# A ten-stage transformer on one core: another order for tables, weight splits and turned blocks at the beginning and at stage boundaries

### What does this kernel compute?

```python
def first_block(x, ...):
    for l in range(2):
        h = rms_norm(x, attn_norm[l])
        proj = h @ w_in[l]                    # then four attentions: mix
        ...
        x = x + mix @ w_o[l]
        h = rms_norm(x, ffn_norm[l])
        x = x + (silu(h @ w_gate[l]) * (h @ w_up[l])) @ w_down[l]
    return rms_norm(x, final_norm)

def second_block(x, ...):
    for i in range(2):
        x = x + 0.5 * swiglu(rms_norm_2(x, norm_gains[i, 0]), ffn_w_gate_up[i, 0], ffn_w_down[i, 0])
        h = rms_norm_2(x, norm_gains[i, 1])
        x = x + (stick_breaking_attention(h, ...) if i == 0 else sliding_window_attention(h, ...))
        x = x + 0.5 * swiglu(rms_norm_2(x, norm_gains[i, 2]), ffn_w_gate_up[i, 1], ffn_w_down[i, 1])
    return x
```

### What does the change do?

At the beginning: TensorE runs 18 transposes of the identity before its first real work and 6 after the first four turned chunks. ScalarE runs one small `Square` ahead of the first turned chunk. The four splits of the first weight tile stand between the first four turned chunks, on ScalarE and on VectorE, instead of behind them. The tables for the attention biases are loaded ahead of weight tile 2 instead of behind tile 3, the other constants and the small up-projections later, and the product that builds the bias table stands one project step earlier. GpSimd takes the rows for the near mask ahead of the first norm. In attention 0 and 1 both halves of the split of the third tile come behind the late turned chunks.

At stage boundaries: six stages turn their chunks into banks 2, 3, 4, 5, 6, 7, 2, 3 in place of 2, 3, 4, 5 twice. For `f2`, `sb` and `sw` VectorE takes the lower parts of the late turned chunks ahead of the split of the second weight tile. Between `f1` and `f2` the second half of the gains of the final norm comes ahead of that split too, and the final norm itself behind it.

```diff
+        AFTER_DOWN = [2, 3, 4, 5, 6, 7, 2, 3]
+        TURNS_FIRST = ("sb", "sw", "f2")
...
-             1: Turned("h1", x, x_ready("f0"), [2, 3, 4, 5], gains_at=G_ATTN + KC, cols=cols),
+             1: Turned("h1", x, x_ready("f0"), AFTER_DOWN, gains_at=G_ATTN + KC, cols=cols),
...
             load_weights(1)
-            e.dma_start(const[:, P:CW], i["constants"][:, P:CW]).then_inc(*d_const.inc("const"))
-            load_up(0)
+            e.dma_start(t5_const, i["table_constants"]).then_inc(*d_t5_in.inc("const"))
+            e.dma_start(t5_rows, i["t5_table"]).then_inc(*d_t5_in.inc("t5"))
+            e.dma_start(na_rows, i["na_rpb"].rearrange("l h r c -> (l h r) c")).then_inc(*d_na_in.inc("na"))
...
                 load_weights(n)
+                if n == 2:
+                    e.dma_start(const[:, P:CW], i["constants"][:, P:CW]).then_inc(*d_const.inc("const"))
                 if n == 3:
-                    e.dma_start(t5_const, i["table_constants"]).then_inc(*d_t5_in.inc("const"))
-                    e.dma_start(t5_rows, i["t5_table"]).then_inc(*d_t5_in.inc("t5"))
-                    e.dma_start(na_rows, i["na_rpb"].rearrange("l h r c -> (l h r) c")).then_inc(*d_na_in.inc("na"))
-                if n == 4:
+                    load_up(0)
                     w.wait_ge(v_t5, "line")
...
+            def keep_busy(n):
+                w.wait_ge(d_ident, "ident")
+                for _ in range(n):
+                    e.transpose(ps[:, 6, 0:P], ident, ident)
...
-                        if l == 0 and at == 2:
+                        if l == 0 and at == 1:
                             first_tables()
...
-            w.wait_ge(d_ident, "ident")
+            keep_busy(18)
             w.wait_ge(d_gains, G_MLAKV)
...
             for n in range(4):
                 turn(T[0], n)
+            keep_busy(6)
...
         def scalar_program(e, w):
+            def first_split(k):
+                w.wait_ge(d_chunk[k], 0)
+                e.activation(weights(w_hi, 0)[:, k], weights(raw, 0)[:, k], ACT.Copy).then_inc(*hi_split.inc((0, k)))
...
-                split(tile_ + 2, half_)
+                if m in (0, 1) and (g, n) == (0, 0):
+                    if half_:
+                        split(tile_ + 2, 0)
+                        split(tile_ + 2, 1)
+                else:
+                    split(tile_ + 2, half_)
...
+            w.wait_ge(d_ident, "ident")
+            squares[0] = (squared, "table")
+            e.activation(junk[:, 0:1], ident[:, 0:1], ACT.Square).then_inc(*squared.inc("table"))
             for n in range(4):
                 turn(T[0], n)
-            split(0)
+                first_split(n)
             split(1)
...
         def vector_program(e, w):
             def turns_rest(t_):
-                if t_.name == "hf2":
-                    turn(t_, 3)
-                    times_gains(1)
                 for n in range(4, KC):
                     turn(t_, n)
-                if t_.name == "hf2":
-                    w.wait_ge(rstd, "final")
...
+            def final_norm():
+                w.wait_ge(rstd, "final")
...
                 if turns_late(m, g, n, half_):
                     turns_rest(t_)
+                    if m in TURNS_FIRST:
+                        split(tile_ + 1)
...
                     if g == 0:
-                        for n in range(NEXT_EARLY[f"f{k}"], 3 if k == 2 else 4):
+                        for n in range(NEXT_EARLY[f"f{k}"], 4):
                             turn(t_, n)
+                        if k == 2:
+                            turns_rest(t_)
+                            split(ups[0][1])
                     split(ups[g][0] + 2)
                     if g == 0:
-                        turns_rest(t_)
+                        if k == 2:
+                            final_norm()
+                        else:
+                            turns_rest(t_)
...
                 add_to_x(stage, 1, 1, (used, downs[NFG - 1]), scale_of[k][:, 1:2])
-                split(downs[NFG - 1] + 2)
+                if k == 1:
+                    times_gains(1)
+                if NEXT[stage] and NEXT[stage][0] not in TURNS_FIRST:
+                    split(downs[NFG - 1] + 2)
...
         def pool_program(e, w):
...
             def first_layer():
                 if l:
                     near_mask()
+                else:
+                    near_rows()
                 norm(T[l])
-                if l == 0:
-                    near_rows()
```

More of the change, by code:

```diff
@@ L315, in program @@
         T = {0: Turned("h0", x, lambda c: [(d_x, "x0")] if c < 4 else [(d_x_late, "x1")], [2, 3, 4, 5], gains_at=G_ATTN, cols=cols),
-             1: Turned("h1", x, x_ready("f0"), [2, 3, 4, 5], gains_at=G_ATTN + KC, cols=cols),
-             "sb": Turned("hsb", x, x_ready("f2"), [2, 3, 4, 5], gains_at=G_NORM2 + KC, cols=cols),
-             "sw": Turned("hsw", x, x_ready("f4"), [2, 3, 4, 5], gains_at=G_NORM2 + 4 * KC, cols=cols),
+             1: Turned("h1", x, x_ready("f0"), AFTER_DOWN, gains_at=G_ATTN + KC, cols=cols),
+             "sb": Turned("hsb", x, x_ready("f2"), AFTER_DOWN, gains_at=G_NORM2 + KC, cols=cols),
+             "sw": Turned("hsw", x, x_ready("f4"), AFTER_DOWN, gains_at=G_NORM2 + 4 * KC, cols=cols),
              "f0": Turned("hf0", x, x_ready(0), [4, 5, 6, 7], AFTER_OUT, G_FFN, cols),
              "f1": Turned("hf1", x, x_ready(1), [4, 5, 6, 7], AFTER_OUT, G_FFN + KC, cols),
-             "f2": Turned("hf2", final_x, lambda c: [(final_y, c // 4)], [2, 3, 4, 5], gains_at=G_NORM2, cols=cols),
+             "f2": Turned("hf2", final_x, lambda c: [(final_y, c // 4)], AFTER_DOWN, gains_at=G_NORM2, cols=cols),
              "f3": Turned("hf3", x, x_ready("sb"), [4, 5, 6, 7], gains_at=G_NORM2 + 2 * KC, cols=cols),
-             "f4": Turned("hf4", x, x_ready("f3"), [2, 3, 4, 5], gains_at=G_NORM2 + 3 * KC, cols=cols),
+             "f4": Turned("hf4", x, x_ready("f3"), AFTER_DOWN, gains_at=G_NORM2 + 3 * KC, cols=cols),
              "f5": Turned("hf5", x, x_ready("sw"), [4, 5, 6, 7], gains_at=G_NORM2 + 5 * KC, cols=cols)}
@@ L1173, in split @@
                     e.activation(hi[:, k], r[:, k], ACT.Copy).then_inc(*hi_split.inc(n if half_ else (n, 0)))
[L1174 to L1178, removed]
                     return
@@ L1510, in vector_program, with first_split @@
         def vector_program(e, w):
+            def first_split(k):
+                w.wait_ge(hi_split, (0, k))
+                e.tensor_tensor(weights(w_lo, 0)[:, k], weights(raw, 0)[:, k], weights(w_hi, 0)[:, k].bitcast(F32), ALU.subtract
+                                ).then_inc(*lo_split.inc((0, k)))
             def split(n, half_=None):
@@ L1519, in split @@
                                     ).then_inc(*lo_split.inc(n if half_ else (n, 0)))
[L1520 to L1525, removed]
                     return
@@ L1556, in turns_rest @@
             def turns_rest(t_):
-                if t_.name == "hf2":
-                    turn(t_, 3)
-                    times_gains(1)
                 for n in range(4, KC):
                     turn(t_, n)
-                if t_.name == "hf2":
-                    w.wait_ge(rstd, "final")
[L1564 to L1569, removed]
+            def final_norm():
+                w.wait_ge(rstd, "final")
+                for n in range(2):
+                    for t in range(NT):
+                        a = slice(512 * n, 512 * n + 512)
+                        w.wait_ge(final_y, n)
+                        e.tensor_scalar(x[:, t, a], final_x[:, t, a], y_r1[:, t:t + 1], None, ALU.mult
+                                        ).then_inc(*final_x_done.inc((n, t)))
             def column_half(m, g, n, half_):
@@ L2094, in vector_program @@
                 turn(T[0], n)
-            split(0)
+                first_split(n)
+            lo_split.value[0] = lo_split.value[0, 3]
             split(1)
```

### What did one profiled run look like?

The page is one execution under the profiler, slowest core; times in us unless marked ns, Lnnn a source line. Parts: engine busy times, 40 slices in busy tenths (PEclk is TensorE's granted clock), DMA queues, the critical chain, the costliest instruction groups (busy, mean ns, idle before and its releaser), DMA issues.

```text
span 1642.4 us, 25757 instructions
## 1 busy us (share of the span) xinstructions
PE 1604.1 (98%) x11109; PEld 1460.6 (89%) x11109; DVE 936.0 (57%) x1174; ACT 769.3 (47%) x993; POOL 143.4 (9%) x174
## 2 busy tenths in 40 slices
PE   7999999999999999999999999999999998899999
PEld 6888999988899998999988889999999997689998
DVE  4875555567665546554555665545655557665554
ACT  4555433355553444534446654443543345554442
POOL 2241000022310000100000000000100003510000
PEclk9999999999999999999999999999999999999999
DMA  7535555643366554555545345555565553255552
GB/s 274 150 113 168 182 181 180 202 157 110 99 203 193 180 181 157 176 180 182 188 149 175 117 140 181 189 189 186 162 197 180 181 179 103 78 180 182 189 187 84
DMA packets 205658, 274.31 MB, mean 167 GB/s; under 512 B 13940, under 2 KB 172746, under 8 KB 205546
## 3 DMA queue, kind: packets, MB, share of 16 engines
q1 hardware_dynamic: 205406, 272.64, 51.3%
q10 hardware_dynamic: 140, 0.04, 0.0%
HBM read 271.53 MB, written 1.13 MB: 166 GB/s over the span
## 4 chain that ended last, share of the span: by engine, by line
PE 91%; DVE 5%; ACT 2%; issue 1%; DMA 1%; POOL 0%; ACTq 0%; SPq 0%; DVEq 0%
PE ps L651 28%; PE ps L653 28%; PE ps L652 28%; DVE w_lo L1528 2%; PE ps L836 1%; PE ps L846 1%; DVE work L2041 1%; PE ps L866 1%; PE ps L1026 1%; DVE x L1638 1%; DVE hT_lo L1537 1%; ACT work L1443 1%; DMA work<-in_t_table 0%; PE ps L860 0%; PE ps L1043 0%
## 5 line engine op out<-in xcount | busy, mean ns | idle before, releaser
L1528 DVE TENSOR_TENSOR w_lo<-raw,w_hi 128x2048 fp32r<-128x2048 f32 (+1 forms) x203 | 464.0, 2286 | 431.4 <-ACT w_hi L1181 431.1
L651 PE MATMUL ps<-hT_hi,w_hi 128*128 128x256 f32 x2432 | 695.7, 286 | 0.4 <-DVE hT_lo L1537 0.4
L652 PE MATMUL ps<-hT_lo,w_hi 128*128 128x256 f32 x2432 | 688.6, 283 | 0.0
L653 PE MATMUL ps<-hT_hi,w_lo 128*128 128x256 f32 x2432 | 688.5, 283 | 0.0
L1181 ACT ACTIVATE w_hi<-raw 128x2048 fp32r<-128x2048 f32 (+1 forms) x203 | 387.7, 1910 | 397.1 <-PE ps L653 397.1
L651 PEld LDWEIGHTS ps<-hT_hi,w_hi 128*128 128x128 f32 x2432 | 466.4, 192 | 6.4 <-issue 2.4
L652 PEld LDWEIGHTS ps<-hT_lo,w_hi 128*128 128x128 f32 x2432 | 466.5, 192 | 3.8 <-issue 0.5
L653 PEld LDWEIGHTS ps<-hT_hi,w_lo 128*128 128x128 f32 x2432 | 466.4, 192 | 0.0
L651 PE MATMUL ps<-w_hi,ffT 128*128 128x512 f32 x576 | 229.1, 398 | 0.0
L652 PE MATMUL ps<-w_lo,ffT 128*128 128x512 f32 x576 | 227.5, 395 | 0.0
L653 PE MATMUL ps<-w_hi,ffT 128*128 128x512 f32 x576 | 227.4, 395 | 0.0
(11 more groups left out here) (192 smaller groups left out, 1266.5 us busy)
## 6 DMA issues: line engine op xcount, KB each, us to landing
raw<-in_ffn_w_gate_up SPq DMA_DIRECT2D x176, 512.0 KB, 4.7
raw<-in_ffn_w_down SPq DMA_DIRECT2D x44, 1024.0 KB, 4.9
raw<-in_w_gate SPq DMA_DIRECT2D x44, 512.0 KB, 4.0
raw<-in_w_up SPq DMA_DIRECT2D x44, 512.0 KB, 5.0
raw<-in_w_down SPq DMA_DIRECT2D x22, 1024.0 KB, 4.9
raw<-in_w_in SPq DMA_DIRECT2D x18, 1024.0 KB, 5.6
raw<-in_sb_w_in SPq DMA_DIRECT2D x12, 1024.0 KB, 5.2
raw<-in_w_o SPq DMA_DIRECT2D x16, 512.0 KB, 4.4
```

The lines of the kernel that those rows point to most:

```text
L651: e.matmul(o, a_hi, b_hi, start=start, stop=False)
L652: e.matmul(o, a_hi, b_lo, start=False, stop=False)
L653: return e.matmul(o, a_lo, b_hi, start=False, stop=stop)
L1528: e.tensor_tensor(lo, r, hi.bitcast(F32), ALU.subtract).then_inc(*lo_split.inc(n))
```

### How fast was the old version?

| what | value |
|---|---|
| time, median of 3 runs (range) | 1643.58 us (1643.34 to 1644.55) |
| profiled execution: its time, its span | 1644.24 us, 1642.4 us |
| TensorE matmul busy | 1604.1 us (98%) |
| VectorE busy, ScalarE busy | 936.0 us (57%), 769.3 us (47%) |
| GpSimd busy | 143.4 us (9%) |
| DMA, mean | 167 GB/s |
| chain that ended last: TensorE, VectorE, ScalarE | 91%, 5%, 2% |

### What was expected?

TensorE, busy for 1604.1 of 1642.4 us, was taken to bound the kernel. Savings of 8 us at the beginning and 7.5 us at the boundaries gave 1628 us, 8 times in 10 between 1623 and 1635.

### What happened to the run time?

Change in run time: -0.73%.

The changed kernel takes 1631.8 us (median of 4 runs, 1631.63 to 1633.11); beside it on the same chip the kernel before took 1643.46 us (4 runs, 1642.49 to 1644.55). The ratio is 0.9927, 95% interval 0.9915 to 0.9939: faster by 11.7 us. The profiled executions have spans of 1630.0 and 1642.4 us.

The account below looks back on a forecast made before the run.

Parts of the forecast that it names:

- 8 us at the beginning: Beginning: sum claimed for an earlier first product, earlier tables and fewer slow products, 8 us.
- 7.5 at the stage boundaries: Stage boundaries: sum claimed for shorter waits of turning products and a clock kept up between `f1` and `f2`, 7.5 us.
- The first product: Beginning: early Square and splits between turned chunks let the first product begin after one chunk and one split, 2.5 us.
- The bias table's load: Beginning: tables loaded ahead of a weight tile end most of their wait and the 0.9 us behind it, 2.5 us.
- The slow products: Beginning: identity transposes and a shorter gap win back about 3 us from products at 0.55 us in place of 0.35.
- The waits of turning products: Boundaries: gains and late chunks ahead of a split, and two more banks, remove 6 us of 9.1.
- Little that is new stands on the path.: Boundaries: few new delays; the second tile's deferred split, needed about 6 us later, should be just in time.
- the clock that was to be saved: `f1` to `f2`: granted clock 0.66 over 10 us costs about 1.7 us more; a short gap saves most of it.

### Why was the prediction mostly right, and where 4 us went?

The forecast was 1628 us, from 8 us at the beginning and 7.5 at the stage boundaries; the kernel took 1631.8. The main cause of the gain is that TensorE waits less in two places and, behind the shorter waits, runs fewer products at the lower clock: leaving out the transposes of the identity, it is idle for about 6.1 us less and its work takes about 6.3 us less. The traces share it out: the beginning gave 6.4 us (the up-projection product of attention 0 stands at 32.69 us in place of 39.10) and the boundaries 6.0 (2.2 from `f1` to `f2`, 1.5 into `sb`, 0.4 into `f4`, 2.1 from `f4` to `f5`). With the beginning alone changed, the up-projection stood at 32.83 us and every boundary wait was back (5.1 and 4.0 us): in the traces the halves are independent. The shares are good to about 1 us, since the median of that kernel, 1639.0 us, puts the beginning at 5.2 us.

- **The first product, priced at 2.5 us.** Right: it starts 2.1 us earlier. With the four splits of the first weight tile behind the four turned chunks again, and without the small early operation that makes ScalarE load its function table ahead of time, the kernel took 1634.5 us and the up-projection came 2.6 us later.
- **The bias table's load, priced at 2.5 of 3.1 us.** Earlier loading did shorten the wait, but the size was off. The wait fell from 2.3 to 1.0 us only, because TensorE, 2 us earlier itself, still comes before the table, which lands at 12.8 us. The other 0.9 us, counted as a gap behind the wait, could not be won: it is idle time of the weight loads alone (0.86 us in both kernels), in which TensorE multiplies the table itself (1.02 us). So the table gave 1.3 us as a term of the sum. But the terms do not add up: with the tables and the product that uses them in their old places, and the early first product kept, TensorE waited 6.2 us for the table and the up-projection came at 39.47 us. All 6.4 us of the beginning were gone. With the new load order and the late first product, 3.8 of them were left.
- **The slow products, priced at 3 us.** The gain came, about 3.5 us: from the first product to the up-projection it takes 4.3 us less, of which the table's wait is 1.3, and a new wait of 0.5 us for a late lower weight part is in it. The first dozen products go at 0.55 us in the kernel before and at 0.35 in the changed one, and no second slow stretch follows the table's wait. But the transposes of the identity, which I named first, brought nothing in the traces: without them the up-projection stood at 32.72 us. Four products were slow then, and the 0.5 us by which the table's wait was shorter paid for them. (That kernel's median, 1632.5 us, leaves a loss of up to 1 us open.) By comparison, what kept the clock low in the kernel before was the idle 2.7 us between the turned chunks and the first product: in the kernel without transposes, where that gap is 0.35 us, products went at 0.35 us from 10.8 us on, with work from 6.6 us on as before; in the kernel before fast work begins at 16.1 us. With the gap left at 1.9 us and the transposes kept, the clock fell to the lower level. The length of a gap does not settle it alone: in other executions of the changed beginning the clock held behind 1.74 us of waiting for the table and fell behind 1.27.
- **The waits of turning products, priced at 6 of 9.1 us.** These are the waits of the transposes that turn `x`, for the multiplied gains of the final norm and for banks that hold chunks not yet lowered. They fell by 8.3 us, to 0.8. With VectorE's order put back and the new banks kept the kernel took 1635.35 us: only 0.1 us was left of the gain from `f1` to `f2`, but 1.3 of 1.5 us into `sb` and about half of the 2.1 from `f4` to `f5`. I had not told the two apart.
- **"Little that is new stands on the path."** This step failed. From `f1` to `f2` most of the gain turned into a new wait of 2.1 us at the row sums, where TensorE needs a diagonal that GpSimd writes, and the clock that was to be saved fell behind it instead (0.83 over the 10 us from 665 us). I looked at VectorE's deferred splits as work that might be late for TensorE, and three were: by 0.9 us at the second tile of `f2`, and by 0.5 us each at the third tile of attention 0 and 1. I did not ask whom they would hold up while they run. The splits now stand beside GpSimd's norm, and a GpSimd operation of 0.7 us that starts just behind a split lasts 2.8. With VectorE made to wait there until GpSimd was through, and nothing else altered, those operations took 0.69 and 0.73 us, the wait was gone, the stretch from `f1`'s addition to `f2`'s took 192.5 us in place of 196.35, and the kernel 1629.2 us. The rival was that ScalarE's squares, from which GpSimd makes the norm, come too late; in that kernel the last of them started as before, 16.0 us behind `f1`'s addition.

Those 3.8 us are as large as the miss of the forecast, but in part that is luck. By the traces the beginning fell 1.6 us short of its 8 and the boundaries 1.5 short of their 7.5; another 0.7 is that the traced run of the kernel before took 1644.24 us and not the 1643.58 that the forecast counts from. Without the new wait the boundaries gave 9.8 us, 2.3 more than forecast: too low a price for the turning products had covered part of a wait that was priced at nothing.

The Trainium skill says this of the two engines ("SBUF — State Buffer", section "Who interferes with whom"): a VectorE instruction with two SBUF inputs contends with a GpSimd instruction that reads SBUF, the pair of ports that they share is an exclusive lock, and the order of issue decides which of the two blocks. This case's trace agrees: the split reads two SBUF operands, the GpSimd operation took 2.79 us behind it and 0.82 us ahead of it. The other direction is not seen here: a split that started 0.29 us after a GpSimd operation of 0.82 us took its usual 2.29 us. A sign of it stood in the trace of the kernel before, where a GpSimd operation that takes 0.19 us in the changed kernel lasted 2.16 us beside a split, and TensorE did not wait for it:

```profile
669.14 2.29 DVE L1528 TENSOR_TENSOR w_lo<-raw,w_hi 128x2048 fp32r<-128x2048 f32 x1 [1.92 <-ACT w_hi L1181]
...
669.33 2.16 POOL L2135 TENSOR_TENSOR small<-small 128x2 f32<-128x2 f32 x1
```

The range, 1623 to 1635 us, held the time; even with that wait gone the kernel stayed, at 1629.2, above the 1628 forecast. What stays open is how often GpSimd comes first by chance: all four runs of the changed kernel lie within 1.5 us, while those of the kernel with the old load order fell into two groups (1634.8 and 1635.2, and 1638.9 to 1639.5 us) about as far apart as this wait with its clock costs; only one of each kernel was traced.

### What carries over to other kernels?

When work of one engine is moved to close a gap, look at what else runs in the place it moves to: a chain of short GpSimd operations beside long two-operand VectorE operations is worth one explicit wait that lets the short chain through first (here 3.8 us of the traced stretch). Two changes that each shorten a different wait in front of the same engine need not add: take each out alone, since here the earlier start was worth 2.6 us with the new load order and nothing with the old one. Before adding work that only keeps an engine busy, close the gap and see whether the clock holds by itself.

### What was unexpected in the hardware?

GpSimd's small operations stretch from 0.7 to 2.8 us when they start behind VectorE's split; a lead of 0.29 us against a lag of 0.05 us went with 3.8 us of the kernel's time. In the changed kernel and in that without the identity transposes the row sums of `f2` waited the same 2.1 us, yet the granted clock fell to 0.83 (665 to 675 us) in the first and stayed at 1.00 in the second, which is 1.5 us between two executions of the same instructions. In the kernel with the splits behind the turned chunks it fell again behind the same wait. Windows of the kernel without the identity transposes:

```profile
665.00:675.00 10.00, 10.00 (x77) 9.63 (x77) 5.65 (x6) 5.42 (x5) 0.00 (x0) 1.00 0.45 160
```

And the granted clock of the records reads 1.00 from 8 to 16 us in the kernel before, while its products there take 0.55 us as at the lower level of 1.2 GHz: at the very start of a program, the durations tell more than the clock column.
